# One input transfer moved from the sync engine's queue to ScalarE's queue in a single-layer decoder kernel

## The edit

The transfer of `p` (256 KB) is taken out of the sync engine's list, where it was first, and is issued by ScalarE ahead of its two small transfers. Its bytes, its destination and its semaphore stay the same.

```diff
@@ block.sync
-            nc.sync.dma_start(p_sb[:, :, :], p.rearrange("(t p) c -> p t c", p=P)).then_inc(p_in, 16)
             nc.sync.dma_start(pp_raw, cols_half(w_pp, 0, 0)).then_inc(pp_in, 16)
             load_x(0)
             first_group(0)
@@ block.scalar
+            nc.scalar.dma_start(p_sb[:, :, :], p.rearrange("(t p) c -> p t c", p=P)).then_inc(p_in, 16)
             nc.scalar.dma_start(mix_rows[:, :], g_mix.rearrange("(k p) -> k p", p=P)).then_inc(mix_in, 16)
             nc.scalar.dma_start(pos_i[:, :], positions.rearrange("(t p) -> t p", p=P)).then_inc(pos_in, 16)
             nc.scalar.preload_act_table(ACT.Sin)
```

## What the kernel has to compute

```
u = RMSNorm(x); z = u @ W_in               # gated linear attention and softmax attention heads
h = x + concat(GLA, MoBA) @ W_out
h = h + square(relu(RMSNorm(h) @ W_up)) @ W_down
gate = sigmoid(RMSNorm(h) @ W_pg)
e = RMSNorm(p @ W_pp)                      # p: (256, 256), W_pp: (256, 1024)
out = h + gate * e
```

## Where the time went without the edit

| | us |
|---|---|
| median of three runs | 331.58 |
| lowest and highest | 330.52 and 331.76 |
| the profiled execution | 331.71 |
| its span | 330.0 |
| TensorE matmul busy | 324.0 (98%) |
| VectorE busy | 223.4 (68%) |
| ScalarE busy | 185.1 (56%) |

### One profiled run, no edit

The page is one execution under the profiler, slowest core; times in us unless marked ns, Lnnn a source line. Parts: engine busy times, 40 slices in busy tenths (PEclk is TensorE's granted clock), DMA queues, the critical chain, the costliest instruction groups (busy, mean ns, idle before and its releaser), DMA issues.

```text
span 330.0 us, 4339 instructions
## 1 busy us (share of the span) xinstructions
PE 324.0 (98%) x1687; PEld 271.2 (82%) x1687; DVE 223.4 (68%) x323; ACT 185.1 (56%) x263; POOL 20.8 (6%) x33
## 2 busy tenths in 40 slices
PE   8899999999999999999999999999999999999995
PEld 3787888887888889888888888888888888888884
DVE  4688899586975588777556565575465655756863
ACT  3697974678555638645543555355435553635841
POOL 4005440001500000000000000000000000000000
PEclk9999999999999999999999999999999999999999
DMA  6988676743345362765666656556655655570002
GB/s 208 393 268 312 203 240 189 234 147 127 103 153 158 113 225 79 244 196 182 204 190 189 200 191 188 193 174 207 193 185 196 193 191 183 169 222 4 2 32 95
DMA packets 26248, 59.21 MB, mean 179 GB/s; under 512 B 2106, under 2 KB 3188, under 8 KB 26228
## 3 DMA queue, kind: packets, MB, share of 16 engines
q1 hardware_dynamic: 26208, 58.93, 55.1%
q10 hardware_dynamic: 20, 0.01, 0.0%
HBM read 57.88 MB, written 1.05 MB: 179 GB/s over the span
## 4 chain that ended last, share of the span: by engine, by line
PE 96%; DMA 2%; SPq 0%; DVE 0%; ACT 0%; issue 0%
PE ps L1040 18%; PE ps L1044 18%; PE ps L1041 18%; PE ps L1332 17%; PE ps L1335 9%; PE ps L1064 3%; DMA h<-in_x 2%; PE ps L1071 2%; PE ps L1397 1%; PE ps L1396 1%; PE ps L1398 1%; PE ps L1087 1%; PE ps L1352 1%; PE ps L1263 1%; PE ps L1190 1%; PE ps L1216 1%
## 5 line engine op out<-in xcount | busy, mean ns | idle before, releaser
L928 DVE TENSOR_TENSOR w_lo<-w_raw,w_hi 128x1024 fp32r<-128x1024 f32 x56 | 68.5, 1225 | 55.9 <-ACT w_hi L556 55.8
L556 ACT ACTIVATE w_hi<-w_raw 128x1024 fp32r<-128x1024 f32 x56 | 59.4, 1062 | 74.2 <-PE ps L1335 40.2
L1332 PE MATMUL ps<-act_hl,w_hi 128*128 128x512 f32 x248 | 77.8, 395 | 0.0
L602 DVE TENSOR_TENSOR w_lo<-w_raw,w_hi 128x1024 fp32r<-128x1024 f32 x48 | 60.0, 1260 | 18.9 <-ACT w_hi L336 18.6
L336 ACT ACTIVATE w_hi<-w_raw 128x1024 fp32r<-128x1024 f32 x48 | 50.4, 1059 | 29.7 <-PE ps L1044 29.7
L1040 PE MATMUL ps<-w_hi,mix_hi 128*128 128x512 f32 x160 | 62.5, 391 | 0.0
L1041 PE MATMUL ps<-w_lo,mix_hi 128*128 128x512 f32 x160 | 62.3, 389 | 0.0
L1335 PEld LDWEIGHTS ps<-act_hl,w_lo 128*128 128x128 f32 x248 | 46.6, 188 | 11.0
L1044 PE MATMUL ps<-w_hi,mix_lo 128*128 128x512 f32 x160 | 49.9, 389 | 0.0
L1335 PE MATMUL ps<-act_hl,w_lo 128*128 128x256 f32 x248 | 48.7, 278 | 0.0
L1040 PE MATMUL ps<-w_hi,act_hl 128*128 128x512 f32 x96 | 38.8, 404 | 0.0
(11 more groups left out here) (240 smaller groups left out, 338.0 us busy)
## 6 DMA issues: line engine op xcount, KB each, us to landing
w_raw<-in_w_up SPq DMA_DIRECT2D x32, 512.0 KB, 4.3
w_raw<-in_w_down SPq DMA_DIRECT2D x32, 512.0 KB, 4.2
w_raw<-in_w_in SPq DMA_DIRECT2D x20, 512.0 KB, 5.3
w_raw<-in_w_out SPq DMA_DIRECT2D x8, 512.0 KB, 3.3
w_raw<-in_w_ple_gate SPq DMA_DIRECT2D x8, 512.0 KB, 4.5
w_raw<-in_w_in SPq DMA_DIRECT2D x4, 528.0 KB, 9.6
h<-in_x SPq DMA_DIRECT2D x2, 512.0 KB, 8.6
out<-z SPq DMA_DIRECT2D x3, 256.0 KB, 2.0
```

Source lines behind the costliest of these rows:

```text
L556: nc.scalar.activation(halfmat(w_hi, v, 2), raw_half(v), ACT.Copy).then_inc(hi_done, 1)
L602: nc.vector.tensor_tensor(halfmat(w_lo, v, 2), raw_half(v), halfmat(w_hi, v, 2).bitcast(F32), ALU.subtract).then_inc(lo_done, 1)
L928: nc.vector.tensor_tensor(halfmat(w_lo, v, 2), raw_half(v), halfmat(w_hi, v, 2).bitcast(F32), ALU.subtract).then_inc(lo_done, 1)
L1332: nc.tensor.matmul(ps[:, bank + nt, :], wh[:, k, u], act_hl[:, 2 * j + k, :, :], start=j == 0 and k == 0, stop=False, skip_group_check=True)
```

## On the chip

Run time went up by 0.87%.

| | before | after |
|---|---|---|
| median of 5 runs | 331.58 us | 333.95 us |
| lowest and highest | 330.52 and 332.23 us | 333.55 and 334.89 us |
| profiled execution | 331.71 us | 334.89 us |
| its span | 330.0 us | 333.1 us |

The ratio after to before is 1.0087, with a 95% interval of 1.007 to 1.0104: slower, by 2.4 us in the medians, at the low end of what the interval allows (2.3 to 3.4 us).

What follows compares the result with a forecast made beforehand. TensorE was taken to bound the kernel once the first half of x has arrived, with the issues of p and the weights and x's transfer before that. The sum was 331.58 minus about 0.2, predicted 331.4 us, range 330.5 to 332.3.

Steps and rivals of the forecast that it cites:

- `p` might come some 0.5 us later: At the kernel's start: p shares the transfer engines with the weights, so its transposes may come some 0.5 us later.
- TensorE's 0.7 us of idle time ahead of x: After the available terms of p @ W_pp: TensorE idled about 0.7 us for x, absorbing p's delay unless x is much earlier.
- x, issued 0.5 us earlier, would land earlier by about half of that: At the start: weights and x are issued about 0.50 us earlier; about half of that was expected as earlier landing.
- The way to the other side: At the start: p and rows over a microsecond late overrun 0.7 us slack, near 332.6 us; slower by over 0.5%: 0.06.

## Review

### Why the prediction was wrong

The main cause of the slowdown is that `p` and the projection's weights are now issued on two queues at the same moment, 0.81 us, and the two queues share the 16 transfer engines. `p` landed at 6.3 us instead of 3.6. With `p` still on ScalarE's queue but the weights issued 0.4 us behind it, `p` landed at 3.6 us again and the kernel took 331.93 us, against 333.95 us for the change and 331.58 us before. The late `p` costs twice: TensorE waits for it, and its clock rises later.

1. **That `p` might come some 0.5 us later, and that TensorE's 0.7 us of idle time ahead of x absorbs it: this step failed.** The delay was 2.7 us, over five times as much. I had counted bytes (the same 256 KB through the same engines) and not places in line. Before, `p` was at the head of one queue with the weights and x behind it, and the other queue carried only 5 KB. After, its packets had to wait first for the weights' start, and then took turns with them: from 3.5 to 4.5 us ScalarE's queue moved 78 packets and the sync engine's 81. With `p`'s packets 1 KB long and the others 2 KB, `p` got one third of the bytes. Fetched in 2 KB packets it landed 1.0 us earlier (5.3 us) and the kernel took 333.24 us. The Trainium skill, page "DMA: Bandwidth & Descriptors", section "Queues, rings and completion order", says that each transfer engine goes round the queue rows that have work and takes a whole packet from one before it switches. The equal counts agree with such turns; they don't show their order within the microsecond, and with the weights on ScalarE's queue and `p` on the sync engine's the counts were 95 and 68.

2. **That ScalarE's queue is slow by itself is ruled out.** With `p` alone on it and the sync engine held back, `p` landed 2.7 us after its issue, against 2.8 us in the kernel before. With `p` first on the sync engine's queue and the weights on ScalarE's, `p` took 4.5 us.

3. **The step that was missing: TensorE's clock at the start.** The eight products of the projection that stand ahead of x took 3.75 us (0.47 us each) where they had taken 2.09 us (6.37 to 8.46 us, mostly 0.23 each). TensorE did not slow down for the wait, it had not been fast yet: the six warm-up products took 0.46 us each in both kernels. Before, it worked without a wait from 1.26 to 6.14 us and was fast from 6.37 us on. After, an idle time of 2.46 us broke this stretch, and it stayed slow until after 12 us. The view by stretch prints a granted clock of 1.00 throughout for both kernels, but the trace's first record of a granted clock stands at 6.3 us before and at 12.7 us after, and what is printed ahead of it is no reading. Where the weights were held back until `p` had landed, the view does show the lower level: TensorE idled 2.1 us, ran the first products fast, and then had a granted clock of 0.50, which is 1.2 of 2.4 GHz, with products of 628 ns, the duration that they had in the changed kernel (393 ns before). The Trainium skill, page "TensorE: Matmul & The Clock Gate", Part 1, names 1.2 GHz as the level of TensorE by default and after it was idle, and 2.4 GHz as that of a busy engine. The slow first products of these traces agree. With six more warm-up products in the idle stretch, the same eight took 2.11 us and the kernel 332.73 us. So 1.2 us of the 2.4 us were this by the medians, and nearly 2 of the 3.2 us by the profiles.

   The idle time needn't be long. With the weights issued 0.4 us behind `p`, TensorE idled only 0.66 us, for the positions' row, and the eight products still took 3.10 us. The kernel was as fast as before all the same, since TensorE then had no wait for x, which had been 0.71 us. Each of these readings is from one profiled execution, and what sets the moment at which the clock rises was not tested.

4. **That x, issued 0.5 us earlier, would land earlier by about half of that: mis-sized, and it bought nothing.** x landed 6.4 us after its issue at 1.31 us, so at 7.7 us and not at 9.1, 1.4 us earlier. `p`'s bytes were no less ahead of it, since `p` had landed at 6.3 us; the transfer engines moved more in this stretch, 403 GB/s from 5 to 6 us where they had moved 231, and why is open. But TensorE transposes x only after the first products of the projection, and it came to x at 12.4 us. The old critical wait on x was gone, and a longer wait stood ahead of it in TensorE's order.

5. **The sum, from the two profiled executions.** The first product of x with W_in started 3.23 us later (11.31 to 14.54): +2.66 for `p`'s transposes (3.80 to 6.46), +1.66 for the eight products (2.09 to 3.75), -0.71 for the wait on x that fell away, and -0.38 for three shorter stretches between (2.57 to 2.39 from `p`'s transposes to the first product, 0.66 to 0.56 for the transposes of x, and 0.56 to 0.46 ahead of the first product of x). The spans differ by 3.1 us, so nothing was given back in the 320 us behind.

6. **The way to the other side had the right mechanism and the wrong weight.** I named `p` arriving over a microsecond late as the strongest counter-case, at 332.6 us, and gave slower by over 0.5% a chance of 0.06. It came, and was 1.4 us worse than that. The price of 1.0 us, with the 0.7 us of idle time to be used up first, stands for a delay of about 1.7 us; it was 2.7 us, and the slower products (1.66 us) were not in its price. The rows behind `p` had no part in it in the changed kernel: TensorE took them without a wait at 7.48 us. When `p` came early again, the positions' row did hold TensorE, for 0.66 us.

What stays open is why, when both queues are issued at 0.81 us, the sync engine's started first (its packets move before 2.0 us, those of ScalarE's queue only after 2.5). It was so in all four kernels in which ScalarE's queue began with a transfer of 256 or 512 KB. It wasn't so in the kernel before, where ScalarE's queue began with the 4 KB of `g_mix`, issued at 0.81 us too: 14 of its packets moved before 2.5 us. The head start of 0.4 us reverses it, which shows that the order of issue can decide; how a tie is settled was not tried.

### What to carry to other kernels

A second queue saves the issue time of the first (0.5 us here) and takes away the order between the two transfers. The transfer that an engine waits for first should stand alone at the head, or be issued clearly ahead of what the other queue brings; if it must share, long packets get it a larger share. When a transfer at the start of a kernel may come later, price two things: the wait, and the time for which TensorE stays at its lower clock because its first stretch of work was broken (until 12.7 us here, not 6.3). Then take off what later waits hide: 0.71 us here.

### What the runs showed of the hardware that was not expected

- Two queues moved nearly equal numbers of packets in the same microsecond: 81 and 78 with 2 KB against 1 KB, and 89 and 90 with 2 KB against 2 KB. In the kernel with the weights on ScalarE's queue it was 68 and 95.
- Of two large transfers issued at the same time, one began about a microsecond behind the other: none of ScalarE's packets moved in the changed kernel before 2.5 us, while alone the same queue moved 118 packets from 1.5 to 2.5 us.
- Idle time in TensorE's first stretch of work went with a later rise of its clock: fast products from 6.4 us where only 0.23 us of idle time stood before them, but eight products in 3.75 us behind 2.46 us of idle time, and in 3.10 us behind only 0.66 us.
- The granted clock that the view prints is 1.00 for the slow products of the changed kernel and 0.50 for equally slow ones (628 ns) in the kernel with the weights held back. Ahead of a trace's first clock record the durations tell the level, not the printed clock.
